# A two-layer diffusion backbone on one core: the first matrix unit behind each inner norm runs on unnormalised activations

## The chip, the cores and the metric

The kernel runs on one core of a Trainium2 chip. The metric is the device time of one execution in microseconds (us). The engines are PE (TensorE, matrix products), DVE (VectorE), ACT (ScalarE), POOL (idle here) and SP, whose queue only issues DMAs. Each engine executes its own instructions in program order; engines meet at semaphores.

## The reference

```python
def rms_norm(x, g):
    y = xf * lax.rsqrt(jnp.mean(xf * xf, axis=-1, keepdims=True) + EPS)
    return y * g
def modulate(x, g, shift, scale):
    return rms_norm(x, g) * (1 + scale) + shift
...
# layer 0: attention and short convolution, layer 1: Hyena
x = x + g1 * (mix(modulate(x, norm_mix_g[l], sh1, sc1) @ w_in) @ w_out)
x = x + g2 * ffn(modulate(x, norm_ffn_g[l], sh2, sc2), w1, w2)   # ffn: square(relu(h @ w1)) @ w2
...
return rms_norm(x, final_g)
```

There are 256 tokens, width 2048 and MLP width 8192. `sh`, `sc` and `g1`, `g2` come from `silu(c) @ mod_w + mod_b`, a product of one row with 2048x12288 weights per layer. For one token t the norm is a single factor r(t), so `modulate(x) @ W` is also `r * ((x * (1 + scale) * g) @ W) + shift @ W`.

## The kernel before, in words

Activations lie transposed: 128 partitions, 16 chunks `k` of the width, 256 tokens. All products are made of fp32 values cut in two fp32r halves ("hi" is the rounded value, "lo" the rest): hi x hi, hi x lo and lo x hi. The work is 93 **units**. A unit is one block of 2048x512 weights times the activations, in four steps `kg` of 512 rows. For each step SP brings 1 MB into `w_raw[kg]`, ACT copies it to `w_hi` (`hi`, L1413 on), DVE subtracts to `w_lo` (`lo`, L885 on), and PE multiplies 16 weight tiles of w_hi, then 16 of w_lo. `w_hi` and `w_lo` have two slots, so `hi(u, kg)` waits until step kg-2 was multiplied.

A **wide** unit (`gemm_wide`, L574) multiplies w_hi with 512 columns (both halves of the activations side by side), and its results take four banks; units alternate between the banks `acc` and `aux`. A **narrow** unit (`gemm`, L511) multiplies twice 256 columns into one half of the banks. Behind a wide unit ACT copies the second half out (`low_halves`), DVE adds the first (`all_sums`), and a `post` follows: the activation function or the residual. Each engine's order is written out by hand in a `body` (DVE L908, ACT L1426): `body(u)` holds hi/lo of steps 2 and 3 of unit u, of steps 0 and 1 of unit u+1, and the evacuation of unit u.

Modulation vectors are made beside the units: SP brings tiles of `mod_rest` (128x1024), DVE multiplies and sums each against the silu row (L899), 8 tiles make 4 columns of `mv`. Which unit takes which tiles is dealt by `share`. Tiles have four slots in the MLPs and two in Hyena (`NARROW`); SP waits for `m_steps` (tiles that DVE finished) before it issues the next one, in one queue with the weights (`unit`, L415, and `mod_tiles`, L404).

There are three **inner entries**, at which a product starts on a freshly normalised x: entry 1 before the MLP of layer 0 (unit `U_F0`), entry 2 before Hyena (`U_D`), entry 3 before the MLP of layer 1 (`U_F1`). At each the unit ahead is narrow and "closing": it finishes bank by bank, so that `closing_residual` updates x and ACT squares it piecewise. Then, one after the other: PE sums the squares (`norm_sums`), DVE and ACT make the root (`root`), PE spreads it over the partitions (`norm_spread`, L622), and DVE and ACT normalise 16 chunks in turn (`modulate`, L1034 and L1487), while PE takes each chunk as it comes (`opening`).

```python
            norm(2, rstd)
            modulate(32, x_items(48))
            with act.Fori(0, 3) as q:
                mlp(q, q * 8 + U_F0, 8, q * 16 + 12)
```

## Time and profile before

| | us |
|---|---|
| times of three runs | 2459.90, 2461.82, 2462.75 |
| median | 2461.82 |
| span of the profiled execution, first to last instruction | 2461.7 |
| PE busy | 2365.8 (96%), 14336 matmuls |
| DVE busy | 1827.1 (74%) |
| ACT busy | 1020.7 (41%) |
| DMA | 613.80 MB, 249 GB/s |

The profiled execution's own time is not given apart from its span; the span lies 0.1 us below the median. Busy time is what an engine spent executing; a busy share near 1 says that the rest of the engines work beside it. The mean granted clock of PE over the span is 0.974.

### The profile page before, as it was taken

Reading aid. Unit: us, or ns where it says so; the run is one execution under the profiler, and the core shown is the slowest. Engines: PE = TensorE matmul, PEld = TensorE weight load, DVE = VectorE, ACT = ScalarE, POOL = GpSimd, SP = SyncE. Lnnn points to the kernel's source line nnn. Section 1 sums busy time; section 2 is a strip of 40 time slices with the busy share of each in tenths; the row PEclk is TensorE's granted clock in tenths of the full one; section 3 lists DMA queues with packets and bytes.
Section 4 is the critical chain, followed back from the end, with each engine's and each line's share of the span. In section 5 each row is a group of like instructions: output and inputs, shape, how many; then the busy total and the mean of one; then the engine's idle time right before and its main releaser. Section 6 shows DMA issues by size and latency. Waiting matters only on the chain. (4 is left out here: it accounts for less than half of the span.)

```text
span 2461.7 us, 37186 instructions
## 1 busy us (share of the span) xinstructions
PE 2365.8 (96%) x14336; PEld 2055.0 (83%) x14336; DVE 1827.1 (74%) x2432; ACT 1020.7 (41%) x968; POOL 0.2 (0%) x4
## 2 busy tenths in 40 slices
PE   5989799998999999999989999999899999999998
PEld 2369478887888888888889989999788888888887
DVE  3557769998888888888888777775878655665565
ACT  3532334444444444444443233234444444444444
POOL 0000000000000000000000000000000000000000
PEclk7799899999999999999999999999999999999999
DMA  9887178896888888888875566555677555555552
GB/s 345 303 320 280 48 277 325 334 341 252 307 290 312 314 305 306 298 313 316 300 256 189 206 222 216 201 190 203 231 282 268 185 189 204 187 174 194 199 187 104
DMA packets 266041, 613.80 MB, mean 249 GB/s; under 512 B 12208, under 2 KB 12336, under 8 KB 265456
## 3 DMA queue, kind: packets, MB, share of 16 engines
q1 hardware_dynamic: 260992, 602.08, 68.6%
q10 hardware_dynamic: 4912, 9.77, 1.1%
q8 instruction: 102, 1.67, 0.3%
q14 instruction: 35, 0.29, 0.0%
HBM read 605.51 MB, written 6.29 MB: 249 GB/s over the span
## 5 line engine op out<-in xcount | busy, mean ns | idle before, releaser
L891 DVE TENSOR_TENSOR w_lo<-w_raw,w_hi 128x2048 fp32r<-128x2048 f32 x372 | 849.1, 2289 | 252.7 <-ACT w_hi L1411 237.9
L1411 ACT ACTIVATE w_hi<-w_raw 128x2048 fp32r<-128x2048 f32 x372 | 709.7, 1912 | 572.2 <-PE acc L522 187.8
L579 PE MATMUL acc<-act_a,w_hi 128*128 128x512 f32 x1216 | 293.9, 394 | 8.1 <-issue 4.5
L579 PE MATMUL aux<-act_a,w_hi 128*128 128x512 f32 x1216 | 290.1, 391 | 0.0
L579 PE MATMUL acc<-act_b,w_hi 128*128 128x512 f32 x1216 | 290.1, 391 | 0.0
L579 PEld LDWEIGHTS acc<-act_a,w_hi 128*128 128x128 f32 x1216 | 225.8, 190 | 54.5 <-issue 5.8
L522 PE MATMUL acc<-act_a,w_hi 128*128 128x256 f32 x1920 | 262.6, 287 | 7.3 <-DVE summed L931 4.3
L579 PEld LDWEIGHTS acc<-act_b,w_hi 128*128 128x128 f32 x1216 | 223.5, 188 | 43.2
L579 PEld LDWEIGHTS aux<-act_a,w_hi 128*128 128x128 f32 x1216 | 223.4, 188 | 43.3
L522 PEld LDWEIGHTS acc<-act_a,w_hi 128*128 128x128 f32 x1920 | 248.4, 195 | 10.8 <-issue 4.5
L579 PE MATMUL aux<-act_b,w_hi 128*128 128x512 f32 x1024 | 244.3, 391 | 0.0
L899 DVE SCALAR_TENSOR_TENSOR m_raw<-m_raw,wide 128x1024 f32<-128x1024 f32 x180 | 217.5, 1217 | 5.0 <-DMA m_raw<-mod_rest 4.8
L579 PEld LDWEIGHTS aux<-act_b,w_hi 128*128 128x128 f32 x1024 | 188.2, 188 | 36.4
L899 DVE SCALAR_TENSOR_TENSOR scr<-scr,wide 128x1024 f32<-128x1024 f32 x140 | 169.0, 1218 | 0.0
L605 PEld LDWEIGHTS acc<-act_a,w_lo 128*128 128x128 f32 x1216 | 155.9, 191 | 5.9
L605 PEld LDWEIGHTS aux<-act_a,w_lo 128*128 128x128 f32 x1216 | 155.9, 191 | 5.9
L605 PEld LDWEIGHTS acc<-act_b,w_lo 128*128 128x128 f32 x1216 | 155.9, 191 | 5.9
L605 PE MATMUL acc<-act_b,w_lo 128*128 128x256 f32 x1216 | 157.7, 283 | 0.0
L605 PE MATMUL aux<-act_a,w_lo 128*128 128x256 f32 x1216 | 157.7, 283 | 0.0
L605 PE MATMUL acc<-act_a,w_lo 128*128 128x256 f32 x1216 | 157.7, 283 | 0.0
L605 PEld LDWEIGHTS aux<-act_b,w_lo 128*128 128x128 f32 x1024 | 131.3, 191 | 5.0
L605 PE MATMUL aux<-act_b,w_lo 128*128 128x256 f32 x1024 | 132.8, 283 | 0.0
(163 smaller groups left out, 1986.1 us busy)
## 6 DMA issues: line engine op xcount, KB each, us to landing
w_raw<-ffn_w SPq DMA_DIRECT2D x256, 1024.0 KB, 7.2
m_raw<-mod_rest SPq DMA_DIRECT2D x180, 512.0 KB, 6.5
scr<-mod_rest SPq DMA_DIRECT2D x140, 512.0 KB, 7.0
w_raw<-od_w_in SPq DMA_DIRECT2D x48, 1024.0 KB, 8.1
w_raw<-ev_w_in SPq DMA_DIRECT2D x36, 1024.0 KB, 9.2
w_raw<-mod_first SPq DMA_DIRECT2D x32, 1024.0 KB, 8.8
w_raw<-ev_w_out SPq DMA_DIRECT2D x16, 1024.0 KB, 9.7
w_raw<-od_w_out SPq DMA_DIRECT2D x16, 1024.0 KB, 5.2
```

Of the source, the lines that this page charges most:

```text
L522: return pe.matmul(banks[ft][:, 0:T], w, rhs[:, k, a:a + T], start=start, stop=stop)
L579: return pe.matmul(banks[:, ft, :], w_hi[:, kg % 2, kc * 512 + ft * P:kc * 512 + ft * P + P], rhs[:, k, :], start=(k == 0), stop=False)
L605: mm = pe.matmul(banks[:, ft, 0:T], w_lo[:, kg % 2, kc * 512 + ft * P:kc * 512 + ft * P + P], rhs[:, k, 0:T], start=False, stop=(k == 15))
L891: TT(w_lo[:, kg % 2, :], w_raw[:, kg, :], w_hi[:, kg % 2, :].bitcast(F32), ALU.subtract)\
L899: STT(out=raw, in0=raw, scalar=1.0, in1=wide[:, i % 2 * 1024:i % 2 * 1024 + 1024], op0=ALU.mult, op1=ALU.mult, accum_out=m_part[:, i:i + 1 ...
L1411: return act.activation(out_, in_, func, **kw)
```

## The change

The first unit of each entry multiplies unnormalised activations. `raw_a` is a view of the same memory as `act_a` with 258 columns per chunk and half: 256 of x times gain, and the shift twice. ACT and DVE make it (`raw`, `raw_low`) quarter by quarter (4 chunks) behind each of the four units ahead, which are now all wide. `gemm_raw` makes twice 258 columns of each w_hi tile and 258 of each w_lo tile, with `norm_sums` behind step 0 and `norm_spread` behind step 1. DVE then multiplies the sums with rstd and adds the column of the shift (`raw_sums`, `with_offset`). The normalised act_a that the later units need is made inside the first and second unit (`entry`), in quarters over the memory of raw_a. Tiles of the modulation are dealt past the first unit (`late_share`, `hyena_share`), and scale and shift of one vector pair change places in the host's arrays, so that the scale is there first.

```diff
+def late_share(n, mods):
+    if n == 7:
+        return share(7, 8, mods)
+    return [(c // 8, c % 8) for c in range((n - 1) * 7 * mods // 6, n * 7 * mods // 6)] if n else []
+def hyena_share(n, first):
+    return [EIGHT[0:0], EIGHT[0:5], EIGHT[5:8]][n] if first else share(n, 3, 1)
...
-        NORM_BANKS = {2: acc, 3: acc, 4: acc, 5: acc}
+        NORM_BANKS = {2: aux, 3: aux, 4: aux, 5: acc}
+        act_a = in_a[:, 0:NCH * 2 * T].rearrange("p (k c) -> p k c", k=NCH)
+        raw_a = in_a[:, :].rearrange("p (k a t) -> p k a t", k=NCH, a=2)
...
+            def gemm_raw(u, n, made):
+                for kg in range(4):
+                    pe.wait_ge(hi_done, u * 4 + (kg + 1))
+                    pe.wait_ge(raw_made, made + 4 * (kg + 1))
...
+                                mm = pe.matmul(acc[ft][:, 0:T + 2], w_hi[:, kg % 2, kc * 512 + ft * P:kc * 512 + ft * P + P],
+                                               raw_a[:, k, a, :], start=(k == 0 and a == 0), stop=False)
...
+                    if kg == 0:
+                        norm_sums(n, NORM_BANKS[n][0], 0)
+                    if kg == 1:
+                        norm_spread(n, NORM_BANKS[n][1][:, 0:T])
...
+            def raw_low(i, m, shift):
+                k = slice(4 * m, 4 * m + 4)
+                dve.wait_ge(raw_hi, i * 4 + m + 1)
...
+                TT(raw_a[:, k, 1, 0:T], four_centers(), raw_a[:, k, 0, 0:T].bitcast(F32), ALU.subtract)\
+                    .then_inc(raw_made, 4)
...
+            def entry(n, base, u, one_by_one, post):
+                norm(n)
+                lo(u, 2)
+                lo(u, 3)
+                dve.wait_ge(rstd_ready, n + 1)
+                spread_x(base, 0)
+                dve.wait_ge(raw_made, (n - 1) * 16)
+                spread_x(base, 1)
+                quarter_low(base, 0)
+                quarter_low(base, 1)
+                lo(u + 1, 0)
+                dve.wait_ge(normed, base + 8)
+                spread_x(base, 2)
+                quarter_low(base, 2)
+                raw_sums(u, one_by_one)
+                lo(u + 1, 1)
+                dve.wait_ge(normed, base + 12)
+                spread_x(base, 3)
+                quarter_low(base, 3)
+                post(with_offset(u))
...
+            def evout_post(m):
+                wide_residual(m + U_EVOUT, m, 32, m, m * 4 + 35)
+                dve.wait_ge(mv_ready, 9 + m)
+                raw_low(0, m, 64)
...
+            def raw(i, m, shift):
...
+                for ft in range(4):
+                    mark = own.done(f(summed[:, ft, 1:T + 1], x[:, 4 * m + ft, :], ACT.Copy, scale=gm[:, 4 * m + ft:4 * m + ft + 1]))
+                own.wait(mark)
+                f(raw_a[:, k, 0, 0:T], four_centers(), ACT.Copy).then_inc(raw_hi, 1)
...
+            def quarter_high(base, g, shift):
+                act.wait_ge(xn_ready, base + 4 * g + 4)
...
+                for i in range(4):
...
+                    mark = own.done(f(place[:, i, :], place[:, i, :], ACT.Identity, scale=gm[:, k:k + 1],
+                                      bias=mv[:, shift + k:shift + k + 1]))
+                own.wait(mark)
+                f(act_a[:, 4 * g:4 * g + 4, 0:T], place, ACT.Copy).then_inc(nrm_hi, 4)
...
+            def entry(n, base, u, shift, post=None):
+                hi(u, 2)
                 norm_root(n)
+                hi(u, 3)
+                norm_spread(n, rstd, NORM_BANKS[n][1][:, 0:T])
+                quarter_high(base, 0, shift)
+                quarter_high(base, 1, shift)
+                hi(u + 1, 0)
+                quarter_high(base, 2, shift)
+                hi(u + 1, 1)
+                quarter_high(base, 3, shift)
+                if post:
+                    post()
...
+            entry(2, 32, U_F0, 64, lambda: hidden_high(0, 8))
+            mlp(0, U_F0, 8, 16, started=True)
```

The order of three engines shows what moves. First ACT at entry 1, before: `act_b<-...`, `act_a<-...` and `worked<-x` are evacuation, normalised chunks and squares.

```order
L1411 ACTIVATE w_hi<-w_raw 128x2048 [waits lo_done,hi_used,landed2]
L1411 ACTIVATE w_hi<-w_raw 128x2048 [waits lo_done,hi_used,landed3]
L1411 ACTIVATE w_hi<-w_raw 128x2048 [waits lo_done,hi_used,landed0]
L1411 ACTIVATE worked<-x 128x256 [waits psum_free] x4
L1411 ACTIVATE w_hi<-w_raw 128x2048 [waits lo_done,hi_used,landed1]
L1411 ACT_TABLE_LOAD
L1411 ACTIVATE stat<-stat 128x2 [waits var_ready]
L1411 ACTIVATE rstd<-acc 128x256 [waits bc_full]
L1411 ACTIVATE act_a<-summed,mv 128x256 [waits xn_ready] x16
```

And ACT with the change, in the last part of entry 1 (second quarter to the second unit's step 2):

```order
L1518 ACTIVATE act_a<-summed 128x4x256 [waits act_s]
L1518 ACTIVATE w_hi<-w_raw 128x2048 [waits lo_done,hi_used,landed0]
L1518 ACTIVATE worked<-worked,mv,gm 128x256 [waits xn_ready]
L1518 ACTIVATE worked<-worked,mv,gm 128x256 x3
L1518 ACTIVATE act_a<-worked 128x4x256 [waits act_s]
L1518 ACTIVATE w_hi<-w_raw 128x2048 [waits lo_done,hi_used,landed1]
L1518 ACTIVATE worked<-worked,mv,gm 128x256 [waits xn_ready]
L1518 ACTIVATE worked<-worked,mv,gm 128x256 x3
L1518 ACTIVATE act_a<-worked 128x4x256 [waits act_s]
L1518 ACTIVATE act_b<-worked 128x2x256 [waits b_val] x2
L1518 ACTIVATE w_hi<-w_raw 128x2048 [waits lo_done,hi_used,landed2]
```

The 16 single activations that stood in a row ahead of any unit are four quarters now, and the weight copies of the second unit (`landed0`, `landed1`, `landed2`) stand between and behind them.

DVE at entry 1, before, from the last step of the root:

```order
L1026 TENSOR_TENSOR stat<-stat 128x2 [waits dve_s]
L1031 TENSOR_SCALAR sq_sum<-tab,stat 128x128 [waits dve_s]
L1031 TENSOR_SCALAR sq_sum<-tab,stat 128x128
L1042 SCALAR_TENSOR_TENSOR summed<-x,gm,rstd 128x256 [waits rstd_ready]
L1042 SCALAR_TENSOR_TENSOR summed<-x,gm,rstd 128x256 x2
L1047 SCALAR_TENSOR_TENSOR act_a<-summed,mv,act_a 128x256 [waits nrm_hi]
L1042 SCALAR_TENSOR_TENSOR summed<-x,gm,rstd 128x256
L1047 SCALAR_TENSOR_TENSOR act_a<-summed,mv,act_a 128x256 [waits nrm_hi]
L1042 SCALAR_TENSOR_TENSOR summed<-x,gm,rstd 128x256 [waits normed]
L1047 SCALAR_TENSOR_TENSOR act_a<-summed,mv,act_a 128x256 [waits nrm_hi]
```

DVE with the change, from the weight subtractions of the first unit's steps 2 and 3:

```order
L924 TENSOR_TENSOR w_lo<-w_raw,w_hi 128x2048 [waits ws_free,hi_done] x2
L1106 TENSOR_TENSOR worked<-x,rstd 128x1024 [waits rstd_ready]
L1106 TENSOR_TENSOR summed<-x,rstd 128x4x256 [waits raw_made]
L1113 TENSOR_TENSOR act_a<-worked,act_a 128x4x256 [waits nrm_hi]
L1113 TENSOR_TENSOR act_a<-summed,act_a 128x4x256 [waits nrm_hi]
L924 TENSOR_TENSOR w_lo<-w_raw,w_hi 128x2048 [waits ws_free,hi_done]
L1106 TENSOR_TENSOR worked<-x,rstd 128x1024 [waits normed]
L1113 TENSOR_TENSOR act_a<-worked,act_a 128x4x256 [waits nrm_hi]
L1094 TENSOR_TENSOR summed<-acc,rstd 128x4x256 [waits psum_full]
L1095 COPY offset<-acc 128x4
L924 TENSOR_TENSOR w_lo<-w_raw,w_hi 128x2048 [waits psum_full,hi_done]
L1106 TENSOR_TENSOR worked<-x,rstd 128x1024 [waits normed]
```

Between the root and the first normalised quarter there are two subtractions of weights now, and the subtraction for step 1 of the second unit stands behind the third quarter and the first unit's sums.

SP at entry 2, before (the loads of `U_D`, `U_D + 1` and `U_D + 2` in order, four to a unit, with the modulation tiles between):

```order
L415 DMA w_raw<-od_w_in 128x4x512 [waits lo_done]
L404 DMA scr<-mod_rest 128x1024 [waits m_steps]
L415 DMA w_raw<-od_w_in 128x4x512 [waits lo_done] x2
L404 DMA m_raw<-mod_rest 128x1024 [waits m_steps] x2
L415 DMA w_raw<-od_w_in 128x4x512 [waits lo_done] x4
L404 DMA m_raw<-mod_rest 128x1024 [waits m_steps] x2
L415 DMA w_raw<-od_w_in 128x4x512 [waits lo_done]
L404 DMA m_raw<-mod_rest 128x1024 [waits m_steps]
L415 DMA w_raw<-od_w_in 128x4x512 [waits lo_done] x3
L404 DMA m_raw<-mod_rest 128x1024 [waits m_steps] x2
```

And with the change:

```order
L437 DMA w_raw<-od_w_in 128x4x512 [waits lo_done]
L426 DMA scr<-mod_rest 128x1024 [waits m_steps]
L437 DMA w_raw<-od_w_in 128x4x512 [waits lo_done] x6
L426 DMA m_raw<-mod_rest 128x1024 [waits m_steps] x2
L437 DMA w_raw<-od_w_in 128x4x512 [waits lo_done]
L426 DMA m_raw<-mod_rest 128x1024 [waits m_steps] x2
L437 DMA w_raw<-od_w_in 128x4x512 [waits lo_done]
L426 DMA m_raw<-mod_rest 128x1024 [waits m_steps]
L437 DMA w_raw<-od_w_in 128x4x512 [waits lo_done] x2
L426 DMA m_raw<-mod_rest 128x1024 [waits m_steps] x2
```

Before, the load of step 0 of `U_D + 2` (the first of the run of three) had five tiles of this vector ahead of it, of which DVE works on two in the first unit. Now four tiles are ahead of it (the two pairs), and DVE works on all of them in the second unit.

## Rows read from the trace of the kernel before

**Rows 1.** The page of the profile, busy time by engine.

```profile
PE 2365.8 (96%) x14336; PEld 2055.0 (83%) x14336; DVE 1827.1 (74%) x2432; ACT 1020.7 (41%) x968; POOL 0.2 (0%) x4
```

**Rows 2.** Timeline of PE, entry 1: start us, us, operation, idle before.

```profile
519.27 3.82 PE L579 MATMUL acc<-act_b,w_hi 128*128 128x512 f32 x16
522.92 2.08 PE L605 MATMUL acc<-act_b,w_lo 128*128 128x256 f32 x16
524.84 4.00 PE L522 MATMUL aux<-act_b,w_hi 128*128 128x256 f32 x32
...
547.40 0.64 PE L522 MATMUL aux<-act_b,w_lo 128*128 128x256 f32 x4
...
559.96 5.62 PE L579 MATMUL acc<-act_a,w_hi 128*128 128x512 f32 x16 [2.23 <-issue]
...
585.62 3.82 PE L579 MATMUL aux<-act_a,w_hi 128*128 128x512 f32 x16
```

**Rows 3.** Timeline of PE, entry 2.

```profile
1253.62 4.00 PE L522 MATMUL aux<-act_b,w_hi 128*128 128x256 f32 x32
...
1286.08 6.08 PE L522 MATMUL acc<-act_a,w_hi 128*128 128x256 f32 x32 [2.38 <-DVE act_a L1047]
...
1311.94 4.00 PE L522 MATMUL acc<-act_a,w_hi 128*128 128x256 f32 x32
```

**Rows 4.** Timeline of PE, entry 3.

```profile
1699.84 4.00 PE L522 MATMUL aux<-act_b,w_hi 128*128 128x256 f32 x32
...
1727.46 1.16 PE L622 MATMUL acc<-sq_sum,tab 128*128 128x256 f32 x2 [2.34 <-DVE sq_sum L1031]
1730.85 5.55 PE L579 MATMUL acc<-act_a,w_hi 128*128 128x512 f32 x16 [2.23 <-issue]
...
1756.50 3.82 PE L579 MATMUL aux<-act_a,w_hi 128*128 128x512 f32 x16
```

**Rows 5.** PE in windows of 1 us, entry 2: stretch, length, busy, granted clock, DMA.

```profile
1287.00:1288.00 1.00, 1.00 (x7) 0.50 0.00 0
```

**Rows 6.** Timeline of ACT behind the unit that ends at 524.84.

```profile
530.68 1.61 ACT L1411 ACTIVATE worked<-x 128x256 f32<-128x256 f32 x4 [2.75 <-DVE x L992]
532.19 1.90 ACT L1411 ACTIVATE w_hi<-w_raw 128x2048 fp32r<-128x2048 f32 x1
```

**Rows 7.** ACT: timeline of the last unit's scaled copies; groups by form (mean ns).

```profile
2387.32 1.70 ACT L1411 ACTIVATE scr<-x,vec 128x256 f32<-128x256 f32 x4
2388.93 3.71 ACT L1411 ACTIVATE w_hi<-w_raw 128x2048 fp32r<-128x2048 f32 x2
...
L1411 ACT ACTIVATE decay<-decay 128x1024 f32<-128x1024 f32 x4 | 4.2, 1054 | 9.2 <-DMA decay<-decay_in 8.3 <-ACT worked L1411 0.8
```

**Rows 8.** Timeline of DVE behind the unit that ends at 524.84.

```profile
526.22 1.23 DVE L951 TENSOR_TENSOR summed<-acc,summed 128x1024 f32<-128x1024 f32 x1 [0.86 <-ACT summed L1411]
527.96 2.29 DVE L891 TENSOR_TENSOR w_lo<-w_raw,w_hi 128x2048 fp32r<-128x2048 f32 x1 [0.51 <-ACT w_hi L1411]
530.17 1.66 DVE L992 SCALAR_TENSOR_TENSOR x<-summed,mv,x 128x256 f32<-128x256 f32 x4
531.75 2.00 DVE L973 TENSOR_TENSOR sq_sum<-sq_sum,worked 128x256 f32<-128x256 f32 x4
533.67 1.22 DVE L899 SCALAR_TENSOR_TENSOR m_raw<-m_raw,wide 128x1024 f32<-128x1024 f32 x1
```

**Rows 9.** Timeline of DVE, entry 3: first step of the norm.

```profile
1725.25 0.16 DVE L1020 TENSOR_SCALAR stat<-acc 128x2 f32<-128x2 f32 x1 [0.70 <-PE acc L616]
```

**Rows 10.** Timeline of ACT, entry 1.

```profile
553.46 1.28 ACT L1411 ACT_TABLE_LOAD   x1
```

**Rows 11.** Timeline of DVE, convolution behind the first Hyena unit.

```profile
1314.68 1.38 DVE L1229 TENSOR_SCALAR scr<-summed,vec 128x256 f32<-128x256 f32 x4
1315.98 3.25 DVE L1234 SCALAR_TENSOR_TENSOR scr<-summed,vec,scr 128x256 f32<-128x256 f32 x8
```

**Rows 12.** The page, DMA issues: KB each, us from issue to landing.

```profile
w_raw<-od_w_in SPq DMA_DIRECT2D x48, 1024.0 KB, 8.1
```

More of the change, by code:

```diff
@@ L510, in _, with gemm @@
         def _(pe):
[L511 removed]
+            def gemm(u, rhs, ready=None, with_ctx=False, mid=None, first=False, closing=False, banks=acc):
                 def product(part, kg, ft, kc, a):
@@ L821, in mlp @@
                     gemm(u + 7, act_b, first=True, closing=True, banks=aux)
-            mlp(0, U_F0, 32, 16, opening=True)
-            for q in range(1, 3):
+            gemm_raw(U_F0, 2, 0)
+            mlp(0, U_F0, 32, 16, started=True)
+            for q in range(1, 4):
                 mlp(q, q * 8 + U_F0, 32, q * 16 + 16)
-            mlp(3, 24 + U_F0, 32, 64, closing=True)
-            norm(3)
             def inverse(j):
@@ L864, in _ @@
             gemm(U_ODOUT, act_b, (b_made, 80, 1), mid=lambda: inverse(3))
-            for m in range(1, 3):
+            for m in range(1, 4):
                 gemm_wide(m + U_ODOUT, act_b, None, BANKS[m % 2])
-            pe.wait_ge(psum_free, 4 * (U_ODOUT + 2))
-            gemm(U_ODOUT + 3, act_b, first=True, closing=True, banks=aux)
-            norm(4)
-            mlp(0, U_F1, 64, 96, opening=True)
+            gemm_raw(U_F1, 4, 32)
+            mlp(0, U_F1, 64, 96, started=True)
             for q in range(1, 3):
@@ new lines, in raw_sums @@
+            def raw_sums(u, one_by_one):
+                if one_by_one:
+                    for ft in range(4):
+                        dve.wait_ge(psum_full, u * 4 + (ft + 1))
+                        own.done(TT(center(ft), acc[ft][:, 0:T], rstd[:, :], ALU.mult))
+                        dve.tensor_copy(offset[:, ft:ft + 1], acc[ft][:, T:T + 1]).then_inc(psum_free, 1)
+                else:
+                    dve.wait_ge(psum_full, u * 4 + 4)
+                    own.done(TT(four_centers(), acc4[:, :, 0:T], rstd[:, :].unsqueeze(1).to_broadcast([P, 4, T]), ALU.mult))
+                    dve.tensor_copy(offset[:, :].unsqueeze(2), acc4[:, :, T:T + 1]).then_inc(psum_free, 4)
@@ L1048, in modulate @@
                             in1=dst[:, k, 0:T].bitcast(F32), op0=ALU.add, op1=ALU.subtract).then_inc(normed, 1)
-                    if i == 9 and between:
-                        between()
-            def gain(dst, scale, g):
-                own.wait(own.done(STT(out=dst[:, :], in0=scale, scalar=1.0, in1=g, op0=ALU.add, op1=ALU.mult)))
             for tt in range(2):
@@ L1284, in mlp_mods, with residual_post @@
+            def mlp_mods(q, u, layer, f0, mu, count, first_gate, xu, step, started=False, ending=False):
+                low0 = 136 * layer + LOW_F0
+                gate = 80 + 96 * layer
+                def residual_post(v, n):
+                    wide_residual(v, n - 4, gate, xu + (n - 4), step + (n * 4 - 15), first_gate + n - 3)
+                    if ending:
+                        raw_low(1, n - 4, 96)
+                for n in range(1 if started else 0, 8):
                     if n == 4:
@@ L1649, in hyena @@
                 for n in range(3):
+                    if first and n == 0:
+                        entry(3, 48, U_D, 96)
+                        continue
                     body(j * 3 + (U_D + n), mid=None if n or first else (lambda: y_high(j - 1)),
@@ L1660, in _, with odout_evac @@
                 hyena(j)
-            body(U_ODOUT, lambda: squares(U_ODOUT, 0), mid=lambda: y_high(3))
-            for m in range(1, 3):
-                body(m + U_ODOUT, lambda: wide_squares(m, m * 4 + 68), banks=BANKS[m % 2])
-            body(U_ODOUT + 3, lambda: squares(U_ODOUT + 3, 3), closing=True)
-            norm(4, rstd)
-            modulate(64, x_items(144))
-            with act.Fori(0, 3) as q:
-                mlp(q, q * 8 + U_F1, 88, q * 16 + 80)
-            mlp(3, 24 + U_F1, 88, 128, closing=True, last=True)
+            def odout_evac(m):
+                if m:
+                    wide_squares(m, m * 4 + 76)
+                else:
+                    squares(U_ODOUT, 0)
+                raw(2, m, 144)
+            body(U_ODOUT, lambda: odout_evac(0), mid=lambda: y_high(3))
+            for m in range(1, 4):
+                body(m + U_ODOUT, lambda: odout_evac(m), banks=BANKS[m % 2], made=32 + 4 * m)
+            entry(4, 64, U_F1, 144, lambda: hidden_high(0, 88))
+            mlp(0, U_F1, 88, 92, started=True)
+            with act.Fori(1, 3) as q:
+                mlp(q, q * 8 + U_F1, 88, q * 16 + 92)
+            mlp(3, 24 + U_F1, 88, 140, last=True)
             norm_root(5)
@@ L1725 @@
     vec = np.zeros((P, NVEC), np.float32)
+    D = D_MODEL
+    order = [0, 1, 2, 4, 3, 5] + list(range(6, 12))
+    mod_b = np.concatenate([g["mod_b"].reshape(12, D)[i] for i in order])
     put = {
-        "c": columns(g["c"]), "c_ctx": columns(g["c_ctx"]), "mod_b": columns(g["mod_b"]),
+        "c": columns(g["c"]), "c_ctx": columns(g["c_ctx"]), "mod_b": columns(mod_b),
         "mix_g": columns(g["norm_mix_g"]), "ffn_g": columns(g["norm_ffn_g"]), "final_g": columns(g["final_g"]),
```

267 lines of the change are left out of this document (149 added, 118 removed).

## The prediction

> **What bounds the kernel now.** I read the page first: PE is busy 96% of the span [rows 1], so outside the start only what makes PE wait, or what it computes, is worth anything. Then PE's timeline. A step of a wide unit takes 3.65 + 1.92 = 5.57 us (start to start), a unit 22.28; the closing narrow unit runs from 524.84 to 547.88 (547.40 and four products of 0.12), that is 23.04 [rows 2]. Units follow without a gap, except at the entries. I measure each entry from where the unit ahead would end if it were wide to the start of the third unit behind it, which is one start-to-start length after the second:
> - entry 1: 547.12 to 585.62 + 22.28 = 607.90, so 60.8 us [rows 2];
> - entry 2: 1275.90 to 1311.94 + 23.04 = 1334.98, so 59.1 [rows 3];
> - entry 3: 1722.12 to 1756.50 + 22.28 = 1778.78, so 56.7 [rows 4].
>
> Two units should take 44.56, 46.08 and 44.56. The entries cost 16.2, 13.0 and 12.1 us, 41.3 in all, and that is all the change can win. Some 1.8 to 2.1 of each is the clock: the first w_hi group behind the wait takes 5.62, 6.08 and 5.55 us where 3.82 or 4.00 is normal [rows 2 to 4], and the granted clock there is 0.50 [rows 5], its level of 1.2 GHz.
>
> **What is added on PE** is little. A raw unit is narrow: 192 products of 258 columns. No row has 258. 256 columns take 0.120, 512 columns 3.65/16 = 0.228 [rows 2]. I take 0.120, the nearer row; a unit then takes 23.1 us. The upper bound is 192 x 0.108 = 21 us more; the lower is no change. The norm's products inside the unit take 0.6 + 0.55 us.
>
> **What is added on ACT and DVE decides.** E is the end of the last unit ahead. I lay the two queues out in their written order.
>
> Behind every unit ahead of an entry, ACT squares x until E + 7.35 (530.68 to 532.19 at E = 524.84 [rows 6]) and goes on with the weight copy for step 2 of the next unit. Now `raw` stands between: a small copy 0.2, four scaled copies 1.61 (as 2387.32 to 2388.93), one copy of 1024 at 1.05 [rows 7]. ACT ends it at E + 10.2, and the weight copy of 1.90 at 12.1. PE wants it at E + 11.14. So each of these units waits 1.0 us: three at entry 2, two at entry 3 (behind its narrow first unit nothing is late). At entry 1 DVE is full as well: `raw_low` has to wait for ACT and ends at E + 11.6 instead of 8.8 [rows 8]; seven tiles at 1.15, three weight subtractions at 2.2 and 0.4 are 15.05, so the next `all_sums` starts at E + 26.7 where E + 24.7 would do. Carried through four units with 6, 7, 6 and 7 tiles, PE's waits are 1.0, 2.3 and 1.4: E moves by 4.7 at entry 1, by 3.0 at entry 2 and by 2.0 at entry 3.
>
> The entry itself, entry 3 first, from E = 0. DVE's last adds end at 8.85 [rows 8]; PE has finished step 0 at 5.8 and waits 3.1. But DVE begins the norm only behind `raw_low`, at 11.65; from its first step to the spread is 2.2 (1725.25 to 1727.46 [rows 4, 9]), so 13.85. Then come two weight subtractions, to 18.25. PE ends the raw unit at 27.5. From 18.25 ACT and DVE hand each other one thing at a time. With 1.2 for an instruction of 1024 on DVE [rows 8] and 2.8 for a quarter on ACT (1.61 + 1.05 [rows 7] and 0.1 for the semaphore):
> - DVE spreads quarter 0, 19.45; ACT makes quarters 0 and 1, 25.05, and copies w_hi for step 0 of the second unit, 26.95; DVE subtracts, 29.15, and spreads quarter 2, 30.35; ACT makes it, 33.1, and copies w_hi for step 1, 35.0 (PE wants it at 33.1);
> - DVE makes the low quarter, 34.35, the raw sums, 35.7, w_lo for step 1, 37.9, and spreads quarter 3, 39.1; ACT makes it, 41.95; DVE makes the low quarter, 43.15, adds the offset, 44.4;
> - three half-width instructions of 0.6 (activation function twice on DVE, its copy on ACT), 46.2; only then ACT copies w_hi for step 2: 48.15.
>
> PE wants that at 40.6 and waits 7.5 us. Two steps remain, 11.1: the third unit starts at 59.25. PE's wait is as long as the old one at entry 3 (1722.88 to 1730.85 [rows 4]), so I charge the clock again, 1.8. No row excludes 0.
> - **Entry 3**: 2.0 + 59.25 + 1.8 = 63.0 against 56.7: +6.3.
> - **Entry 1**: the same, with the table load of 1.28 [rows 10], which stands behind a weight copy in ACT's order and so in front of the root, and with DVE 1.5 late: 4.7 + 62.0 + 1.8 = 68.5 against 60.8: +7.7.
> - **Entry 2**: no activation function; ACT copies for step 2 at about 42.7. Instead the sums are fetched one by one (+0.8) and DVE convolves for 4.5 [rows 11], until 49.7, then handles the first modulation tile, 50.85, and w_lo for step 2, 53.05, the second tile, 54.2. SP is held there too: tile 2 of the vector may be fetched only when tile 0 is done, tile 3 when tile 1 is done, and the weights of the third unit's step 0 queue behind both. They are issued at 54.2, land 7.3 later (8.1 in the median [rows 12]; 7.3 at this place), w_hi is there at 63.4, w_lo at 65.65; tiles 3 and 4 follow, 67.95, and the first bank is free at 68.4, where PE (one set of banks) needs it at 61. So 3.0 + 68.4 + 1.9 = 73.3 against 59.1: +14.2.
>
> The tiles dealt past the first unit cost nothing elsewhere: 6 instead of 5 in a unit is 1.15 us on DVE, and it stood idle about 2 us before `all_sums` in such units; if that cover were gone, six units would be late by up to 1.15 each. SP's later loads have a whole unit of lead.
>
> Sum: 6.3 + 7.7 + 14.2 = 28.2 us. From the span of 2461.7 that gives 2489.9; the median of the runs is 0.1 above the span. I predict **2490.0**.
>
> What four scaled activations cost is the row that weighs most, since five such groups stand in an entry's chain: rows 7 have four of 256 columns in 1.61, or 0.40 each.
>
> The Trainium skill (ScalarE: Activation LUTs, Rules for kernel authors) budgets about 0.3 us per ACTIVATE plus 0.83 ns per element. By it a quarter would be 4 x 0.51 + 1.15 = 3.2 us instead of 2.65, a chain 2.7 us longer, and the sum 2498. The trace disagrees with adding the fixed part each time, because instructions in a row overlap it, and I keep the row.
>
> **The rivals.**
> A. *The chain is hidden.* If ACT and DVE work through the quarters before PE comes, only the products and the 3.1 us for the squares are left: 0.85 + 1.15 + 3.1 = 5.1 per entry, 15.3 against 41.3: 2435.7, **faster**. For it: ACT is idle more than half of the time, and the quarters are only 4 of its 16 old single steps each. Against it: each link waits for the one before. It decides where the stretch from 18.25 to 48.15 is 9.4 us shorter in each entry, 20.5 instead of 29.9; below that the kernel gains.
> B. *SP does not hold the third Hyena unit.* If its weights come early and the sums are fetched in time, the third unit starts at 61 rather than 68.4: 2482.6. For it: SP runs far ahead elsewhere. Against it: the two slots and the written order.
> C. *`raw` fits beside the units ahead.* If ACT's copies are shorter or PE's need is later, the 9.7 us ahead of the entries go: 2480.3. Against it: in the last MLP pass ACT already has 1.61 more there and is just in time.
> D. *258 columns run at the price of 512*, or rows that start off a boundary are read slower: 21 us more a raw unit, of which the chain's 7 us wait and PE's slack behind the raw unit hide 7: +14 each, 2532.
>
> That the norm's products do not go where they are said to is excluded by the order of the instructions.
>
> **How the numbers follow.** Main case 0.60; A 0.12, since I sum some thirty links and may have one overlap wrong; B 0.12; C 0.10; D 0.06. The main case's own spread is the clock (down 5.5) and 10% on the chain (3 per entry, 9 up or down). With B and C below it the range is **2474 to 2503**; it leaves out A and D, 0.18. A measurement of this kernel tells about 0.2%, 4.9 us, from no change. Faster 0.11, all from A; same 0.03, from a half-way A or from B and C together; slower 0.86.
>
> **What would show it.** In the changed kernel's PE timeline: a wait of about 3 us for `sq_sum` behind step 0 of each raw unit; a wait for `w_hi` of 7 to 8 us before step 2 of the second unit at entries 1 and 3; waits of about 1 us before step 2 in the units ahead; at entry 2 waits for `w_lo` before step 2's second half and for `summed` or DMA before the third unit. Raw products at 0.12 us. If the w_hi waits are under 1 us, the main case is wrong.

## The result, and the profile after

| | before | after |
|---|---|---|
| median of the runs | 2462.28 us (4 runs, 2459.9 to 2463.73) | 2497.36 us (4 runs, 2495.02 to 2503.83) |
| span of the profiled execution | 2461.7 us | 2493.2 us (its time 2495.02) |
| ratio after / before | | 1.0149, 95% interval 1.0136 to 1.0162 |

The change makes the kernel 1.5% slower, 35 us. Forecast were 2490.0 and a range of 2474 to 2503.

The page of the changed kernel, busy time by engine, against [rows 1]:

```profile
PE 2374.5 (95%) x14272; PEld 2063.2 (83%) x14272; DVE 1839.1 (74%) x2396; ACT 1066.8 (43%) x1053; POOL 0.2 (0%) x4
```

PE is busy 8.7 us longer and the span is 31.5 us longer: most of the loss is waiting. Who makes PE wait stands in the view of waits (engine, line, tile, releaser: us in total, times, longest):

```profile
PE aux L625 <- ACT w_hi L1518: 22.2, 9, 6.4
...
PE acc L548 <- DVE summed L964: 10.6, 4, 6.3
PE aux L654 <- DVE sq_sum L1009: 10.4, 3, 4.3
PE acc L548 <- ACT w_hi L1518: 8.4, 1, 8.4
...
PE acc L625 <- ACT w_hi L1518: 3.6, 3, 2.0
```

Weight copies that come late (22.2 + 3.6) are the largest new wait; the squares (10.4) are the old one in another place. The 8.4 us that the view puts down to `w_hi` in the last line but one are something else, as entry 2 shows below. Now the timeline of PE at entry 3, start and duration in us, against [rows 4]:

```profile
1733.95 3.92 PE L625 MATMUL aux<-act_b,w_hi 128*128 128x512 f32 x16 [0.80 <-ACT w_hi L1518]
...
1745.18 4.01 PE L602 MATMUL acc<-act_a,w_hi 128*128 128x258 f32 x32
1749.03 2.07 PE L609 MATMUL acc<-act_a,w_lo 128*128 128x258 f32 x16
1754.15 1.01 PE L654 MATMUL aux<-tab,sq_sum 128*128 128x1 f32 x4 [3.05 <-DVE sq_sum L1009]
1755.02 6.58 PE L602 MATMUL acc<-act_a,w_hi 128*128 128x258 f32 x32
...
1775.31 3.93 PE L625 MATMUL aux<-act_a,w_hi 128*128 128x512 f32 x16
...
1783.83 5.53 PE L625 MATMUL aux<-act_a,w_hi 128*128 128x512 f32 x16 [2.68 <-ACT w_hi L1518]
1789.20 2.07 PE L643 MATMUL aux<-act_a,w_lo 128*128 128x256 f32 x16
1797.58 5.82 PE L625 MATMUL aux<-act_a,w_hi 128*128 128x512 f32 x16 [6.31 <-ACT w_hi L1518]
...
1810.76 3.82 PE L625 MATMUL acc<-act_a,w_hi 128*128 128x512 f32 x16
```

The raw unit (from 1745.18) does start at once behind the unit ahead. It then waits 3.05 us for the squares; the second unit (from 1775.31) waits 2.68 us before step 1 and 6.31 us before step 2; and the step behind each wait is slow, 6.58, 5.53 and 5.82 us where 4.01 and 3.82 are normal. The windows view shows why (last columns: granted clock, DMA share, GB/s):

```profile
1755.00:1756.00 1.00, 1.00 (x5) 1.00 (x6) 0.56 (x2) 1.00 (x2) 0.00 (x0) 0.50 0.13 49
...
1761.00:1762.00 1.00, 1.00 (x11) 1.00 (x10) 0.00 (x1) 0.32 (x1) 0.00 (x0) 1.00 0.00 0
```

PE is busy in both stretches, at 0.50 of its clock (1.2 GHz) behind the wait and at 1.00 six us later. The kernel before had one such slow step an entry [rows 2 to 5]; this one has three at entries 1 and 3, and three at entry 2, the last of them the first step of the third unit.

Entry 2, against [rows 3]:

```profile
1293.34 1.01 PE L654 MATMUL aux<-tab,sq_sum 128*128 128x1 f32 x4 [3.05 <-DVE sq_sum L1009]
...
1323.05 5.88 PE L548 MATMUL acc<-act_a,w_hi 128*128 128x256 f32 x32 [8.38 <-ACT w_hi L1518]
...
1341.14 2.18 PE L548 MATMUL acc<-act_a,w_lo 128*128 128x256 f32 x16 [0.70 <-DVE w_lo L924]
...
1355.34 6.69 PE L548 MATMUL acc<-act_a,w_hi 128*128 128x256 f32 x32 [6.26 <-DVE summed L964]
```

The second unit starts 8.38 us late. The view names `w_hi`, but ACT's timeline has that copy early, and what came just before 1323.05 stands in DVE's:

```profile
1312.55 1.90 ACT L1518 ACTIVATE w_hi<-w_raw 128x2048 fp32r<-128x2048 f32 x1
```

```profile
1322.42 0.42 DVE L1090 TENSOR_TENSOR summed<-acc,rstd 128x256 f32<-128x256 f32 x1
1322.75 0.15 DVE L1091 COPY offset<-acc 128x1 f32<-128x1 f32 x1
```

That is the release of the first bank: the second Hyena unit writes the banks of the raw unit (`gemm` waits for `psum_free`), and `raw_sums` stands behind quarter 2 in DVE's order. The third unit waits 6.26 us more.

**The account.** The stretch is the prediction's: from where the unit ahead would end without its waits to the start of the third unit. At entry 1 the second ev_w_out unit (the second of the four ahead of the entry) starts at 476.14, three wide units later is 542.98, the third unit starts at 613.14. At entry 2 it is 1281.2 to 1355.34, at entry 3 1743.06 to 1810.76. The column "before" is the prediction's.

| entry | before | forecast | measured | change forecast | change measured |
|---|---|---|---|---|---|
| 1 | 60.8 | 68.5 | 70.2 | +7.7 | +9.4 |
| 2 | 59.1 | 73.3 | 74.2 | +14.2 | +15.1 |
| 3 | 56.7 | 63.0 | 67.7 | +6.3 | +11.0 |

That is 176.6, 204.8 and 212.1 us: +35.5 measured. One value before is 0.7 too small, since the prediction took the third unit to follow the second without a wait:

```profile
1335.67 4.07 PE L522 MATMUL acc<-act_a,w_hi 128*128 128x256 f32 x32 [0.53 <-DVE summed L931]
```

By this row entry 2 took 59.8 before, and the entries grew by 34.8; another 1.2 us stands between the third unit of entry 2 and the units ahead of entry 3, where the third unit's slow first step lies, and the last stretch is 0.5 shorter. The span grew by 31.5 only. The rest lies ahead of all entries. The start of the program is not equally long in every execution. Here are ACT's timelines of the kernel before, then of the changed one:

```profile
30.76 1.06 ACT L1411 ACTIVATE decay<-decay 128x1024 f32<-128x1024 f32 x1 [8.34 <-DMA decay<-decay_in]
```

```profile
27.25 1.06 ACT L1518 ACTIVATE decay<-decay 128x1024 f32<-128x1024 f32 x1 [8.14 <-DMA decay<-decay_in]
```

A transfer lands 3.5 us earlier and the second ev_w_out unit starts 4.2 us earlier (476.14 against 480.30). Over all kernels of this study that start lies between 476.1 and 484.9. So I use a second measure beside the medians: the **tail**, from this start to the end of the span. It is read from one profiled execution of each kernel, where the medians have four runs or more. It is 1981.4 us before and 2017.1 after, +35.7; the pieces above (34.8 + 1.2 - 0.5) explain it to 0.2.

### The profile page after: what moved, and what is told of

It reads as the page before. It is cut to its first block and busy times, and to the rows that moved or that the text cites. A ratio compares the mean times of both kernels' runs of the same rounds, so it can differ in the third digit from the quotient of the medians.

```text
span 2493.2 us, 36933 instructions
## 1 busy us (share of the span) xinstructions
PE 2374.5 (95%) x14272; PEld 2063.2 (83%) x14272; DVE 1839.1 (74%) x2396; ACT 1066.8 (43%) x1053; POOL 0.2 (0%) x4
## 3 DMA queue, kind: packets, MB, share of 16 engines
q1 hardware_dynamic: 260992, 602.08, 67.7%
## 5 line engine op out<-in xcount | busy, mean ns | idle before, releaser
L625 PE MATMUL aux<-act_a,w_hi 128*128 128x512 f32 x1216 | 297.3, 398 | 18.1 <-ACT w_hi L1518 18.1
L625 PE MATMUL aux<-act_b,w_hi 128*128 128x512 f32 x1216 | 290.7, 392 | 4.1 <-ACT w_hi L1518 4.1
L548 PE MATMUL acc<-act_a,w_hi 128*128 128x256 f32 x1792 | 247.4, 289 | 19.1 <-DVE summed L964 10.6
L625 PEld LDWEIGHTS aux<-act_b,w_hi 128*128 128x128 f32 x1216 | 223.5, 188 | 48.3 <-ACT w_hi L1518 5.1
L625 PE MATMUL acc<-act_a,w_hi 128*128 128x512 f32 x1088 | 259.7, 391 | 0.9 <-DVE act_b L1304 0.9
L548 PEld LDWEIGHTS acc<-act_a,w_hi 128*128 128x128 f32 x1792 | 233.8, 196 | 21.8 <-ACT w_hi L1518 15.0
L625 PEld LDWEIGHTS acc<-act_a,w_hi 128*128 128x128 f32 x1088 | 200.0, 188 | 39.9 <-DVE act_b L1304 1.3
L643 PEld LDWEIGHTS aux<-act_b,w_lo 128*128 128x128 f32 x1216 | 155.9, 191 | 5.9
L643 PE MATMUL aux<-act_b,w_lo 128*128 128x256 f32 x1216 | 157.8, 283 | 0.0
L643 PEld LDWEIGHTS acc<-act_a,w_lo 128*128 128x128 f32 x1088 | 139.5, 191 | 5.3
L643 PE MATMUL acc<-act_a,w_lo 128*128 128x256 f32 x1088 | 141.2, 283 | 0.0
```

The costliest lines, as they stand in the source:

```text
L548: return pe.matmul(banks[ft][:, 0:T], w, rhs[:, k, a:a + T], start=start, stop=stop)
L625: return pe.matmul(banks[:, ft, :], w_hi[:, kg % 2, kc * 512 + ft * P:kc * 512 + ft * P + P], rhs[:, k, :], start=(k == 0), stop=False)
L643: mm = pe.matmul(banks[:, ft, 0:T], w_lo[:, kg % 2, kc * 512 + ft * P:kc * 512 + ft * P + P], rhs[:, k, 0:T], start=False, stop=(k == 15))
```

## The experiments

**The tiles alone**, in the kernel before.

```
+            mlp_mods(0, U_F0, 0, 16, MU_F0, 5, MU_F0, 4, 51, late=True)
...
-                         j + MU_D, share(n, 3, 1), slots=NARROW,
+                         j + MU_D, hyena_share(n, first), slots=NARROW,
```

> The kernel before, with the changed kernel's dealing of modulation tiles alone (none in the first unit behind entries 1 and 3, none, 5 and 3 in the first three Hyena units). The whole computation is done. Theory 1 (dealing costs nothing by itself; SP holds the third Hyena unit only because the chain is late there): 2462, within 2 us of before, entry 2 within 1 us of its 59.1. Theory 2 (five tiles and two slots hold SP by themselves): the third Hyena unit starts 3 to 6 us late, 2465 to 2468, with PE waiting for summed or DMA before it.

Measured: 2463.19 us (10 runs), ratio 1.0004 (0.9995 to 1.0014), tail 1981.2 against 1981.4. The third Hyena unit waits 1.80 us for its sums instead of 0.53, and that is all. Theory 1: dealing alone costs nothing that can be measured in the whole.

**The order of the weight copies.**

```
                 lo(u + 1, 0)
                 dve.wait_ge(normed, base + 8)
                 spread_x(base, 2)
+                lo(u + 1, 1)
                 quarter_low(base, 2)
                 raw_sums(u, one_by_one)
-                lo(u + 1, 1)
                 dve.wait_ge(normed, base + 12)
                 spread_x(base, 3)
+                lo(u + 1, 2)
                 quarter_low(base, 3)
+                lo(u + 1, 3)
                 post(with_offset(u))
...
                 hi(u + 1, 0)
+                hi(u + 1, 1)
                 quarter_high(base, 2, shift)
-                hi(u + 1, 1)
+                hi(u + 1, 2)
                 quarter_high(base, 3, shift)
+                hi(u + 1, 3)
```

> The whole computation is done; only the order of work in the three entries differs from the changed kernel: the weight copies for steps 1, 2 and 3 of the second unit (ScalarE's w_hi and VectorE's w_lo) are put into the stretches in which those engines stood idle, ahead of the quarter or the activation function they stood behind. Theory 1 (the written order of the weight copies is the price): the waits of 2.7 and 6.3 to 6.4 us before steps 1 and 2 of the second unit at entries 1 and 3 go, with the low clock behind them (3 us more), and the second unit takes about 22.3 us instead of 35.0 and 35.5. At entry 2 the 8.4 us wait for the banks stays and the third unit comes some 2 us earlier. Sum 27 to 30 us less than the changed kernel's 2497: 2468 to 2471. Theory 2 (the quarters' own chain of scaling, copying and subtracting is the price): PE waits for act_a instead of w_hi, and the time falls by less than 6 us: 2491 or more.

Measured: 2489.02 us (4 runs), tail 2009.7, that is 7.4 to 8.3 us less, and neither theory's number. PE's timeline at entry 3 has theory 1's picture exactly:

```profile
1780.60 3.93 PE L625 MATMUL aux<-act_a,w_hi 128*128 128x512 f32 x16
...
1786.27 3.82 PE L625 MATMUL aux<-act_a,w_hi 128*128 128x512 f32 x16
...
1791.84 3.82 PE L625 MATMUL aux<-act_a,w_hi 128*128 128x512 f32 x16
...
1797.41 3.82 PE L625 MATMUL aux<-act_a,w_hi 128*128 128x512 f32 x16
...
1803.50 3.92 PE L625 MATMUL acc<-act_a,w_hi 128*128 128x512 f32 x16 [0.36 <-ACT w_hi L1522]
```

Not one wait in the second unit. From the raw unit to the third it is 53.0 us instead of 65.6, and 53.6 instead of 65.6 at entry 1: 24.6 us won. So the quarters' own work was not the limit at entries 1 and 3; the place of the weight copies in ACT's order was. It was given back in three places, 17 us in all. At entry 1 the third unit waits 0.35, 0.71 and 3.13 us and has a slow step behind the last, about 7 us in all: the weights of its step 1 were issued only at 603.5, behind a modulation tile whose slot DVE freed at 603.0, since it takes its tiles only behind all the copies. At entry 2 my edit made a wait of its own, seen in ACT's timeline:

```profile
1324.64 1.92 ACT L1522 ACTIVATE w_hi<-w_raw 128x2048 fp32r<-128x2048 f32 x1 [7.74 <-PE acc L548]
1326.47 2.07 ACT L1522 ACTIVATE worked<-worked,mv,gm 128x256 f32<-128x256 f32 x4
```

The copy for step 2 needs PE to be through step 0 of the second unit, PE waits there for banks, and quarter 3 now stands behind that copy. The wait before the third unit rises from 6.26 to 14.15 us and the stretch from 71.0 to 76.4. Some 4.5 us more lie behind the start of the third unit at entry 3 (1.8, with waits of 0.70 and 0.47) and in the later Hyena units (2.7). A copy that is put ahead of other work takes its own waits along.

**`raw` and `raw_low` one place later**, in the units ahead of an entry.

```
                 wide_residual(m + U_ODOUT, m, gate, m + 20, m * 4 + 120)
-                raw_low(2, m, 144)
+                if m == 3:
+                    raw_low(2, 3, 144)
...
+                     mid=lambda: raw_low(2, m - 1, 144))
```

> The whole computation is done. In the units ahead of an entry (all but the last) `raw` and `raw_low` stand one place later, behind the weight copies of step 2 of the next unit. Theory 1 (they make the step-2 copy late): the waits of 0.8, 2.05 and 0.88 us before step 2 at entry 1, 0.8 each at entries 2 and 3 go; 6 to 9 us less than 2497, so 2488 to 2491. Theory 2 (VectorE and ScalarE are simply full there, above all at entry 1 with its 6 to 7 modulation tiles a unit): the waits come back before step 3 or step 0; less than 3 us.

Measured: 2492.57 us (4 runs), 4.8 less, tail 2007.3, 9.8 less. The two measures differ: the profiled execution had the longest start of all (484.90), so its span is only 1.0 us shorter; how long the start was in the runs without a profile is not known. All eight waits ahead of the entries are gone and none came in their place, at entry 1 neither. Theory 1 by the rows; its 6 to 9 us are missed by both measures, on either side. ACT had the time; the work stood one place too early.

**The squares later.**

```
-                    if kg == 0:
+                    if kg == 1:
                         norm_sums(n, NORM_BANKS[n][0], 0)
-                    if kg == 1:
+                    if kg == 2:
                         norm_spread(n, NORM_BANKS[n][1][:, 0:T])
```

> The whole computation is done. In the raw units the norm's two column products stand behind step 1 instead of step 0, and its spread behind step 2 instead of step 1. Theory 1 (the chain behind the spread sets the third unit's start, and PE's wait for the squares is hidden in it): the three waits for sq_sum (4.3, 3.05, 3.05 us) and the low clock of step 1 (1.8, 2.6, 2.6 us) go from the raw unit, 17.5 us in all, but the root is ready at nearly the same time; PE waits longer in the second unit, and the time falls by 3 to 6 us: 2491 to 2494. Theory 2 (the stall inside the raw unit is itself the loss): all of it is won: 2480.

Measured: 2497.23 us (4 runs), tail 2015.4. At entry 3:

```profile
1776.58 6.46 PE L625 MATMUL aux<-act_a,w_hi 128*128 128x512 f32 x16 [4.23 <-ACT w_hi L1518]
...
1785.11 3.93 PE L625 MATMUL aux<-act_a,w_hi 128*128 128x512 f32 x16 [0.17 <-ACT w_hi L1518]
...
1798.85 5.65 PE L625 MATMUL aux<-act_a,w_hi 128*128 128x512 f32 x16 [7.91 <-ACT w_hi L1518]
```

The raw unit loses its 3.05 us wait and its slow step and takes 24.6 us instead of 30.1, and the second unit waits 4.23 us at its start instead. From the raw unit to the third it is 64.1 us for 65.6 at entry 3, 69.9 for 71.0 at entry 2, but 67.5 for 65.6 at entry 1, where the copies of the raw unit itself come late (1.31 and 1.10 us). Theory 1's mechanism, at less than its size: it has 3 to 6 us, and the tail fell by 1.7, the median by 0.1. The stall inside the raw unit was hidden behind the chain.

**Who holds the third Hyena unit.**

```
-    return [EIGHT[0:0], EIGHT[0:5], EIGHT[5:8]][n] if first else share(n, 3, 1)
+    return [EIGHT[0:0], EIGHT[0:2], EIGHT[2:8]][n] if first else share(n, 3, 1)
...
-            with sp.Fori(2, 5) as j:
+            hyena(2, mods(MU_D, hyena_share(2, True)))
+            with sp.Fori(3, 5) as j:
```

> The changed kernel with one thing altered: of the eight modulation tiles of the first Hyena block two go to its second unit and six to its third (five and three before). The whole computation is done. Theory 1 (SyncE, held by tiles 2 and 3 ahead of the third unit's weights, and VectorE, busy with those tiles ahead of the sums, make the third Hyena unit late): its weights are issued a unit earlier, the 6.3 us wait for summed and most of the low clock behind it (2.7) go, entry 2 takes 62 to 64 us from the raw unit's start to the third unit instead of 71.0, 6 to 9 us less in all. Theory 2 (the chain behind the raw unit makes it late, whoever feeds it): 71 us stay, within 2 us of 2497. Theory 3 (the tiles only move the load): entry 2 is shorter, but the third and fourth units wait for summed instead, and the sum is within 3 us of 2497.

Measured: 2489.80 us (4 runs), 7.6 less, tail 2008.7, 8.4 less. SP's timeline at entry 2, changed kernel, then this one:

```profile
1338.91 3.67 SPq L426 DMA_DIRECT2D m_raw<-mod_rest  x2
1342.63 0.43 SPq L437 DMA_DIRECT2D w_raw<-od_w_in  x1
```

```profile
1312.93 35.18 SPq L437 DMA_DIRECT2D w_raw<-od_w_in  x4
1348.89 5.89 SPq L426 DMA_DIRECT2D m_raw<-mod_rest  x2
```

In the changed kernel SP issues tiles 2 and 3 as DVE frees their slots, and only then the weights; here four weight transfers begin at 1312.93. PE's raw unit and third unit with two and six tiles:

```profile
1292.07 4.01 PE L603 MATMUL acc<-act_a,w_hi 128*128 128x258 f32 x32
...
1355.78 4.00 PE L549 MATMUL acc<-act_a,w_hi 128*128 128x256 f32 x32
```

The third unit follows the second without a wait, 63.7 us behind the raw unit instead of 71.0, and later units wait as before. Theory 1. The 8.38 us before the second unit stay, as they should.

**How much of a quarter is the shift.**

```
-                                      f(place[:, i, :], place[:, i, :], ACT.Identity, scale=gm[:, k:k + 1],
-                                      bias=mv[:, shift + k:shift + k + 1]))
+                                      f(place[:, i, :], place[:, i, :], ACT.Copy, scale=gm[:, k:k + 1]))
```

> The changed kernel with ScalarE's four scaled and shifted activations of a quarter made as four scaled copies, so the shift is left out of the normalised activations that the second unit and those behind it read. Theory 1 (the chain of quarters sets the third unit's start one to one, and a shift from a column costs 0.10 us an activation: 2.08 for four against 1.69): each quarter is 0.4 us shorter, the third unit comes 1.2 to 1.6 us earlier at entries 1 and 3, 0 to 1.6 at entry 2; 3 to 4 us in all. Theory 2 (other work sets the pace): no wait of PE in the second unit gets shorter.

This kernel leaves out the shift of the normalised activations. Measured: median 2497.23 us (4 runs), the same; tail 2012.9, 4.2 less. ACT's row at entry 3 in the changed kernel, then here:

```profile
1787.88 2.08 ACT L1518 ACTIVATE worked<-worked,mv,gm 128x256 f32<-128x256 f32 x4 [4.10 <-DVE worked L1106]
```

```profile
1787.41 1.71 ACT L1518 ACTIVATE worked<-worked,gm 128x256 f32<-128x256 f32 x4 [4.10 <-DVE worked L1106]
```

A quarter is 0.37 us shorter, and from the raw unit to the third it is 1.4 us less at entry 3, 0.9 at entry 1, 2.9 at entry 2. PE waits 1.69 us before step 1 (2.68), and 7.54 before step 2 (6.31), since it reaches that sooner. By the tail the chain passes its length on, as theory 1 says; by the medians nothing moved, so the sum is not shown by itself.

The edit also turns the function from Identity into Copy. Rows by form (count, busy us in all, mean ns of one) tell that from the operand; the first is of the kernel before, an Identity with a shift and no scale from a column, the others are of the changed kernel:

```profile
L1411 ACT ACTIVATE act_a<-summed,mv 128x256 fp32r<-128x256 f32 x48 | 23.8, 508 | 19.3 <-DVE summed L1042 19.3
```

```profile
L1518 ACT ACTIVATE summed<-x,gm 128x256 f32<-128x256 f32 x48 | 20.3, 496 | 0.0
L1518 ACT ACTIVATE worked<-worked,mv,gm 128x256 f32<-128x256 f32 x36 | 18.7, 590 | 31.4 <-DVE worked L1106 31.4
```

Identity with one column takes 508 ns, Copy with one 496, Identity with two 590: most of the difference is the second operand.

**All parts together.** Copies ahead, `raw` one place later, `raw_sums` at entry 2 directly behind quarter 1, two and six tiles in the Hyena block, three in the second unit at entries 1 and 3:

```
+                if one_by_one:
+                    dve.wait_ge(normed, base + 8)
+                    raw_sums(u, True)
                 lo(u + 1, 0)
...
+    ends = [0, 0, 3] + [3 + (7 * mods - 3) * i // 5 for i in range(1, 6)]
+    return [(c // 8, c % 8) for c in range(ends[n], ends[n + 1])]
```

> The whole computation is done. Copies ahead of the quarters, `raw` one place later in the units ahead, the raw unit's sums ahead of the weight subtraction at entry 2, three tiles instead of five or six in the second unit at entries 1 and 3, two and six in the Hyena block. From the second ev_w_out unit's start to the end of the span the changed kernel took 2017.1 us, the kernel before 1981.4. Theory 1 (what made the change lose is the order and SyncE's hold, not the quarters or PE's work): 24.5 us from the second units at entries 1 and 3, 9 ahead of the entries, about 17 at entry 2, nothing given back: 1967, and 2446 to 2450 in all, faster than before. Theory 2 (the two engines are simply full around an entry): as in copies_ahead the third and later units wait; 1985 or more, 2466 or more.

Measured: 2450.04 us (5 runs), ratio to before 0.9953 (0.994 to 0.9967), tail 1968.7. Theory 1, to 1.7 us in the tail (1967 expected). The change with its work in another order is faster than the kernel before. From the raw unit to the third: 54.4, 57.3 and 51.7 us. What is left at entry 2 is a 5.13 us wait for `summed` before the third unit.

> As combined, with the norm's column products behind step 1 of the raw unit and the spread behind step 2. Whole computation. Theory 1: the chain had 2 to 3 us of slack behind it in combined, so some 2 to 4 us an entry are won of the 5.7 that PE loses there: 6 to 12 us less than combined. Theory 2 (the chain follows right behind and PE waits in the second unit, with a low clock behind the wait): within 3 us of combined.

Measured: 2453.47 us (5 runs), ratio 0.9965 (0.9951 to 0.9978), tail 1970.6, that is 3.4 us more than combined by the medians and 1.9 by the tail. Theory 2, whose 3 us the medians miss by 0.4. The squares' wait is gone and the same 4.23 us as in the earlier run of this kind stands before the second unit. I had counted slack in the quarters, but what is late is `w_hi` for step 0, behind two quarters on ACT.

**The links taken just in time.** So the last kernel puts the norm's products into the middle of steps (their old places behind the w_lo half are empty) and that copy between the quarters. DVE's order follows: `w_lo` for step 0 and the spread of quarter 2 come ahead of the low half of quarter 1, the raw sums ahead of that of quarter 2. Against combined, for PE, DVE and ACT:

```
                     mm.then_inc(hi_used, 1)
+                    if kg == 1:
+                        norm_sums(n, NORM_BANKS[n][0], 0)
+                    if kg == 2:
+                        norm_spread(n, NORM_BANKS[n][1][:, 0:T])
...
                 quarter_low(base, 0)
+                lo(u + 1, 0)
+                dve.wait_ge(normed, base + 4)
+                spread_x(base, 2)
                 quarter_low(base, 1)
...
                 quarter_high(base, 0, shift)
+                hi(u + 1, 0)
                 quarter_high(base, 1, shift)
-                hi(u + 1, 0)
                 hi(u + 1, 1)
```

> As combined (2450.0 us), whole computation, with the norm's column products behind the w_hi half of step 1 of the raw unit, its spread behind the w_hi half of step 2, and the weight copy for step 0 of the second unit between quarter 0 and quarter 1. Laid out as in the prediction, from E = 0: squares ready at 8.9, PE there at 9.7, the spread at 15.5, rstd at 16.5 (19.2 in the changed kernel), quarter 0 in place at 23.7, PE ready for the second unit at 24.5, quarters 1, 2, 3 at 28.9, 34, 39 where PE wants them at 30, 35.6, 41. Theory 1 (an entry is worth what PE's waits are as soon as each link is just in time): the waits for sq_sum (4.3, 3.0, 3.05) and the low clock of step 1 (1.6 to 2.5) go at all three entries and no wait takes their place at 1 and 3; at entry 2 the single banks are held until about 30 and nearly nothing is won: 10 to 13 us less than combined, 2437 to 2440. Theory 2 (as in combined_sums, the wait moves to the second unit, clock and all): 2447 to 2453.

Measured: 2442.17 us (5 runs), ratio 0.9921 (0.9908 to 0.9935), tail 1957.6, 11.1 less than combined; by the medians it is 7.9 less. The tail is within theory 1's 10 to 13 us, the median of 2442.2 between the two theories and nearer to the first. PE at entry 3:

```profile
1706.61 4.01 PE L604 MATMUL acc<-act_a,w_hi 128*128 128x258 f32 x32
1710.46 2.07 PE L615 MATMUL acc<-act_a,w_lo 128*128 128x258 f32 x16
1712.36 4.02 PE L604 MATMUL acc<-act_a,w_hi 128*128 128x258 f32 x32
1716.22 0.50 PE L656 MATMUL aux<-tab,sq_sum 128*128 128x1 f32 x4
...
1722.67 0.59 PE L662 MATMUL aux<-sq_sum,tab 128*128 128x256 f32 x2
...
1730.91 3.92 PE L627 MATMUL aux<-act_a,w_hi 128*128 128x512 f32 x16
...
1754.34 3.92 PE L627 MATMUL acc<-act_a,w_hi 128*128 128x512 f32 x16 [0.89 <-ACT w_hi L1540]
```

From 1706.61 to 1754.34 there is one wait, 0.89 us, and no slow step: 47.7 us from the raw unit to the third, where 46.1 would be two units without anything (23.1 + 22.3, and 0.7 for the norm). Entry 1 takes 50.4 us (54.4 in combined), with five waits of 0.47 to 0.88 and no slow step, so there theory 1's "no wait" holds only nearly. At entry 2 the banks still hold PE (5.20 us), and 57.3 became 56.5. This kernel is 20 us faster than the one before, and 55 faster than the change as it was made.

## Why the prediction came out as it did

The sign and the mechanism were right and the sum was 7.4 us short. By the steps:

- **PE's added work.** Raw products were taken at 0.120 us; 32 of them take 3.85 from start to start (1745.18 to 1749.03 above), 0.120 each. Rival D is out.
- **Ahead of the entries.** Taken: 1.0 us a unit, and 1.0, 2.3, 1.4 at entry 1, E later by 4.7, 3.0 and 2.0. Measured: waits of 0.80 in units that are 1.05 to 1.1 longer, and 0.81, 2.05, 0.88 at entry 1; E later by 4.5, 3.2 and 2.1. Rival C is out; raw_later shows that the cost is the place and no more.
- **The squares and the raw unit.** Wait 3.1, measured 3.05 at entries 2 and 3 (4.32 at entry 1). The chain's start was set at 18.25, the end of DVE's second weight subtraction. ACT's row and DVE's row at entry 3:

```profile
1761.68 1.92 ACT L1518 ACTIVATE w_hi<-w_raw 128x2048 fp32r<-128x2048 f32 x1 [4.39 <-issue]
```

```profile
1763.63 2.29 DVE L924 TENSOR_TENSOR w_lo<-w_raw,w_hi 128x2048 fp32r<-128x2048 f32 x1 [2.63 <-ACT w_hi L1518]
```

  It ended at 1765.92, 20.7 behind the raw unit's start at 1745.18. **This is the first term that failed:** I charged the low clock once, behind the w_hi wait, but the wait for the squares has one too (6.58 for 4.01), and ACT's copy for step 3 may start only when PE is through step 1's w_hi products. The clock reached the chain through that semaphore: 2.5 us.
- **The quarter.** Taken as 1.61 + 1.05 + 0.1 = 2.8 from [rows 7]; measured 2.08 + 1.06 + 0.1 = 3.2. **This is the second term that failed**, 1.7 us an entry over four quarters. The row I took has a scale from a column; a quarter has a scale and a shift from columns. Four in a row take 1.69 and 2.08 us. The Trainium skill (ScalarE: Activation LUTs, What ACT_TABLE_LOAD costs) has just this: 186 ns + 0.833 ns per element with immediates, 93 ns more for each pointer operand, and 93 ns of overlap back to back. Estimates by that page are 4 x 0.40 + 0.09 = 1.69 us for one operand and 4 x 0.49 + 0.09 = 2.05 for two; both rows agree. The coarser rule that the prediction weighed (the Trainium skill, ScalarE: Activation LUTs, Rules for kernel authors) gave 3.2 for the quarter, which is what was measured, partly by luck: it counts one operand and no overlap, a quarter has two and an overlap, and 93 ns stand against 93. The reason for setting it aside, a row, was a row of another form.
- With both, the copy for step 2, the first of the two in this row of ACT's timeline, ends at 52.3 instead of 48.15, and that is 4.2 of the 4.7 us missing at entry 3.

```profile
1795.64 3.69 ACT L1518 ACTIVATE w_hi<-w_raw 128x2048 fp32r<-128x2048 f32 x2
```

  PE's wait there is 6.3 instead of 7.5, because step 1 starts late and runs slowly before it.
- **Entry 1** should be short by the same amount, and is short by 1.7 only. The table load and DVE's lateness were charged 2.75 more than at entry 3; the stretch from the raw unit to the third is 65.63 against 65.58. The load hides where ACT waits anyway: its next weight copy is released by PE, and ACT waits 2.23 us for it at entry 1 where it waits 4.39 at entry 3.
- **Entry 2** was forecast to 0.9 us, partly by luck. Its chain had the same two terms wrong: the third unit's weights were issued at 58.3 where the forecast has 54.2. But ACT could start on them 5.7 us later (7.3 taken), so the first bank was free at 71.0 (68.4 forecast), and the low clock of 1.9 that I charged before the third unit lies behind it (6.69 us for 4.00): two terms too large made up for most of it. The value before was taken 0.7 too small besides, so against the true 59.8 the change there is +14.4 where +14.2 was forecast. The 8.38 us before the second unit were missed: that it needs the banks of the raw unit stands in the code, and I applied it to the third unit only. They seem to have cost nothing, though no run shows it by itself: DVE is never idle from 1330.79 to 1345.6, then waits 4.69 us for the third unit's weights alone, and frees the first bank two tiles later. Rival B, that SP does not hold the third unit, is out; two_tiles makes it true by hand and wins 8.4 us for the 7.4 that B was given.
- **Rival A**, the chain hidden, was not so in this order. But its mechanism exists: combined_mid is this chain, hidden at two of three entries. A's time was 2435.7; the best kernel has 2442.2, with entry 2 still open.

## What to carry to other kernels

When work is taken off PE's path and given to two engines that hand each other pieces, write down for each the moment when PE wants each weight copy, and put the copies in the idle gaps of the handover, not behind it; the same work cost 35 us in one order and gained 20 in another. Before moving a copy forward, check what it waits for: if that is PE, the move can close a loop of waits. And take a price only from a row with the same operands, and charge the slow clock behind every wait of PE that is as long as those which had it in a row, not behind the longest alone.
